# Moving the shared expert's weight load and reordering ranks, places and products in the projection stage of a hybrid encoder step

## What was changed

SyncE loads the shared expert's weights (two of 1 MB and two of 512 KB) behind the load of the residual of tile 1 and the stores of tile 0, where they were ahead of both. ScalarE makes their high parts one iteration later. TensorE issues rank 3 (`rank(LAST - 5)`) behind the turn of the last tile, the down product 0 and the last route, where it was ahead of them. VectorE makes the low part of up product 1 ahead of the last total, and the last norm right behind that total. `hidden(1)` goes ahead of `choose_experts(LAST - 1)`; the places 6, 7 and 8 each move ahead by one shared tile, so that place 8 stands ahead of `order_experts`; and `hidden(7)` goes ahead of `block_rows`. No operation is added or dropped.

```diff
+            def shared_weights():
+                sp.wait_ge(s_wlo, KD)
+                sp.wait_ge(s_ss, SUMS)
+                for half, src in enumerate((io.ws_gate, io.ws_up)):
+                    sp.dma_start(in_raw[:, :, D_EXP * half:D_EXP * (half + 1)],
+                                 src[0].rearrange("(k p) n -> p k n", p=P)).then_inc(s_wi, 16)
+                for k in range(2):
+                    sp.dma_start(dn_raw[:, k, :], io.ws_down[0, k * P:(k + 1) * P, :]).then_inc(s_wd, 16)
+
...
-            sp.wait_ge(s_wlo, KD)
-            sp.wait_ge(s_ss, SUMS)
-            for half, src in enumerate((io.ws_gate, io.ws_up)):
-                sp.dma_start(in_raw[:, :, D_EXP * half:D_EXP * (half + 1)],
-                             src[0].rearrange("(k p) n -> p k n", p=P)).then_inc(s_wi, 16)
-            for k in range(2):
-                sp.dma_start(dn_raw[:, k, :], io.ws_down[0, k * P:(k + 1) * P, :]).then_inc(s_wd, 16)
             for i in range(1, N_TILES):
                 sp.wait_ge(s_z, 2 * i)
                 sp.dma_start(res[:, :], io.resid[i * P:(i + 1) * P, :]).then_inc(s_res, 16)
                 finished(i - 1)
+                if i == 1:
+                    shared_weights()
...
-                if 2 <= i < 2 + len(SHARED):
-                    shared_high(i - 2)
+                if 3 <= i < 3 + len(SHARED):
+                    shared_high(i - 3)
...
             turn_hid(0)
-            rank(LAST - 5)
             turn_x(LAST)
             down(0)
             route(LAST)
+            rank(LAST - 5)
             turn_hid(1)
...
+            in_low(LAST + 2)
             total(LAST, 1)
-            in_low(LAST + 2)
+            norm(LAST)
             hidden(0)
             choose_experts(LAST - 2)
-            norm(LAST)
 
             hid_low(0)
             in_low(LAST + 3)
             choose_groups(LAST - 1)
+            hidden(1)
             choose_experts(LAST - 1)
             place(LAST - 6)
-            hidden(1)
...
             hid_low(3)
             in_low(LAST + 6)
             place(LAST - 3)
+            place(LAST - 2)
             hidden(4)
 
             hid_low(4)
             in_low(LAST + 7)
-            place(LAST - 2)
+            place(LAST - 1)
             hidden(5)
 
             hid_low(5)
             in_low(LAST + 8)
-            place(LAST - 1)
+            place(LAST)
             hidden(6)
             order_experts()
 
             hid_low(6)
             in_low(LAST + 9)
-            place(LAST)
+            hidden(7)
             block_rows()
-            hidden(7)
```

## The program it belongs to

```python
# token mixing, its end
mixed = jnp.concatenate([rms_norm(y_ssm, beta_ssm), rms_norm(y_conv, beta_conv)], axis=-1)
mix = mixed @ w_out
hp = layer_norm(DEEPNORM_ALPHA * hp + mp, ln1_g[i], ln1_b[i])      # and hs likewise
tokens = jnp.concatenate([hp.reshape(-1, D_MODEL), hs.reshape(-1, D_MODEL)], axis=0)
# routing
scores = jax.nn.sigmoid(h @ w_router); sel = scores + router_bias
# the 4 best of 8 groups by the sum of their two best, then the 6 best experts of those;
# the six scores are normalised to 2.5 in all
# experts: rows sorted by expert, each expert padded to blocks of 128 rows
hid = jax.nn.silu(xb @ w_gate[e]) * (xb @ w_up[e]); out = hid @ w_down[e]
# shared expert, added to the routed sum
shared = (jax.nn.silu(h @ ws_gate) * (h @ ws_up)) @ ws_down
```

## Where the time went without the edit

| what | before |
|---|---|
| median of three runs | 1440.94 us (1440.78 to 1444.27) |
| the profiled execution's own time | 1441.06 us |
| span of the profile | 1439.2 us |
| granted TensorE clock, mean | 0.948 of full speed |
| PE busy / DVE busy / ACT busy / POOL busy | 87% / 77% / 60% / 51% |
| largest share of the chain that ended last | DMA of the experts' up weights, 33% |

### One profiled run, no edit

How to read it: one execution, slowest core, us unless ns; L and a number is a source line. 1 busy time by engine, 2 the same in 40 slices (tenths; PEclk the granted TensorE clock), 3 DMA queues, 4 the chain that set the end, 5 groups by cost and what they waited for, 6 DMA issues and landing times.

```text
span 1439.2 us, 23624 instructions
## 1 busy us (share of the span) xinstructions
PE 1254.3 (87%) x6341; PEld 1065.2 (74%) x6341; DVE 1113.0 (77%) x1479; ACT 868.2 (60%) x1049; POOL 737.7 (51%) x585
## 2 busy tenths in 40 slices
PE   4789889877879969769999999999999999999930
PEld 3789889874768857658888887878878777787820
DVE  6926976763579966659999998899888979898828
ACT  7522112107355543258888888788878878787736
POOL 1017546510000136426888886778757667686710
PEclk9899999998989989989999999999999999999965
DMA  9332563458232234358989999999999999999676
GB/s 280 120 93 61 91 58 63 62 46 323 84 137 103 103 121 156 117 215 314 368 323 351 359 327 367 329 354 344 329 337 323 345 325 341 331 345 329 182 210 247
DMA packets 113892, 335.07 MB, mean 233 GB/s; under 512 B 30448, under 2 KB 61168, under 8 KB 89248
## 3 DMA queue, kind: packets, MB, share of 16 engines
q1 hardware_dynamic: 88928, 280.51, 55.4%
q0 software_dynamic: 24464, 53.72, 15.3%
q10 hardware_dynamic: 432, 0.07, 0.0%
HBM read 288.77 MB, written 70.61 MB: 250 GB/s over the span
## 4 chain that ended last, share of the span: by engine, by line
DMA 34%; PE 15%; DVE 3%; issue 1%; SPq 1%; ACT 1%; ACTq 1%; DVEq 0%; POOLq 0%
DMA rt_raw_up<-in_w_up_dram 33%; PE moe_p_gu L2289 9%; PE moe_p_dn L2301 4%; PE moe_p_tr L2313 1%; DVE rt_raw_up L2446 1%; DVE rt_raw_up L2447 1%; SPq L2018 1%; DMA rt_raw_up<-acc 1%; DVE moe_dn_l L2400 1%; ACT moe_dn_h L2140 1%; DVE rt_raw_up L2453 1%; DMA acc<-rt_raw_up,moe_idx_t 0%; DMA acc<-moe_y,moe_idx_t 0%; ACTq L2007 0%; PE moe_p_ht L2321 0%
## 5 line engine op out<-in xcount | busy, mean ns | idle before, releaser
L2369 DVE TENSOR_TENSOR moe_up_l<-rt_raw_up,moe_up_h 128x2048 fp32r<-128x2048 f32 x150 | 343.5, 2291 | 83.2 <-ACT moe_up_h L2086 82.9
L2086 ACT ACTIVATE moe_up_h<-rt_raw_up 128x2048 fp32r x150 | 287.5, 1918 | 44.0 <-DMA rt_raw_up<-in_w_up_dram 44.0
L2289 PE MATMUL moe_p_gu<-moe_up_h,moe_x_h 128*128 128x512 f32 x608 | 241.0, 396 | 5.7 <-DVE moe_x_l L2383 4.8
L2289 PE MATMUL moe_p_gu<-moe_up_h,moe_x_l 128*128 128x512 f32 x608 | 240.7, 396 | 0.0
L2289 PE MATMUL moe_p_gu<-moe_up_l,moe_x_h 128*128 128x512 f32 x608 | 240.5, 396 | 0.0
L2224 POOL DMA_INDIRECT moe_xg<-tok,moe_idx_g x76 | 183.3, 2412 | 60.3 <-POOL moe_idx_g L2221 38.9
L2236 POOL DMA_INDIRECT acc<-moe_y,moe_idx_s x72 | 169.9, 2359 | 61.6 <-POOL moe_idx_s L2233 56.0
L2400 DVE TENSOR_TENSOR moe_dn_l<-rt_raw_dn,moe_dn_h 128x2048 fp32r<-128x2048 f32 x74 | 168.8, 2281 | 1.2 <-ACT moe_dn_h L2140 1.1
L1379 POOL DMA_INDIRECT slots<-proj_pay,proj_dst x54 | 54.6, 1012 | 214.9 <-DVE proj_dst L1687 200.9
L2233 POOL COPY moe_idx_s<-keep_small 128x1 int32 (+1 forms) x72 | 115.3, 1601 | 55.7 <-ACT moe_y L2118 55.7
L2140 ACT ACTIVATE moe_dn_h<-rt_raw_dn 128x2048 fp32r x74 | 142.0, 1919 | 1.5 <-issue 1.5
(11 more groups left out here) (465 smaller groups left out, 2679.8 us busy)
## 6 DMA issues: line engine op xcount, KB each, us to landing
rt_raw_up<-in_w_gate_dram SPq DMA_DIRECT2D x64, 1024.0 KB, 9.3
rt_raw_up<-in_w_up_dram SPq DMA_DIRECT2D x64, 1024.0 KB, 21.6
rt_raw_dn<-in_w_down_dram SPq DMA_DIRECT2D x64, 1024.0 KB, 17.5
acc<-rt_raw_dn SPq DMA_DIRECT2D x18, 512.0 KB, 2.7
co_win<-in_w_in_dram SPq DMA_DIRECT2D x16, 512.0 KB, 5.1
rt_raw_up<-acc SPq DMA_DIRECT2D x12, 512.0 KB, 13.7
resid<-trunk_x SPq DMA_DIRECT2D x9, 512.0 KB
proj_res<-resid SPq DMA_DIRECT2D x9, 512.0 KB, 3.2
```

What stands on the lines that cost most here:

```text
L2086: act.activation(up_h[:, par, half, :, :], raw_up[:, bass.ds(slot, 1), half, :, :].rearrange("p a k n -> p (a k) n"), ACT.Copy).then_inc(u ...
L2289: mm = pe.matmul(p_gu[:, par, :].rearrange("p (a n) -> p a n", a=2), x, w, start=(i == 0), stop=(i == len(terms) - 1))
L2369: low = tt(up_l[:, par, half, :, :], raw_up[:, bass.ds(slot, 1), half, :, :].rearrange("p a k n -> p (a k) n"), up_h[:, par, half, :, :].b ...
```

## On the chip

Change in run time: -1.5%.

| what | before | changed |
|---|---|---|
| median | 1442.61 us (4 runs, 1440.78 to 1446.84) | 1421.12 us (4 runs, 1419.40 to 1425.05) |
| ratio to before | | 0.985, 95% interval 0.982 to 0.988 |
| the profiled execution's own time | 1441.06 us | 1425.05 us |
| span of the profile | 1439.2 us | 1423.2 us |
| granted TensorE clock, mean | 0.948 | 0.950 |

The change takes 21.5 us off the median. The projection stage alone is 21.8 us shorter (251.4 less 229.5), and the expert stage behind it is as long as before. The code ahead of the first row sums is the same in both kernels, yet it took 370.6 us in one profiled run and 376.4 in the other (370.6 to 377.4 in all runs of this study). For that reason the experiments are read in stretches that begin at those row sums.

The account below looks back on a forecast made before the run. The projection stage was taken to bound the gain, the expert stage moving along whole: 12 + 8 + 6.4 - 1 = 25.4 us, so 1440.9 becomes 1415.5 us, range 1409 to 1424.

Parts of the forecast that it names:

- The main cause: TensorE's wait of 11.02 us for the residual of tile 1 goes: 11.0 us and 1 us for the slow restart, 12.
- The reason given for it: Residual of tile 1 is issued behind 3 MB of shared weights, at 389.01, and ScalarE gets it at 398.74.
- the strongest way to a slower kernel: Residual of tile 2 queues behind the 3 MB, so the 11 us return one tile later: 1443 us; slower chance 0.02.
- The other half of that way: Each late place stalls TensorE and its clock falls, which eats the other gains; part of the 1443 us case.
- The second pair of waits: TensorE's waits for up product 1's low part, 2.55 us, and rank 3's for place 2, 6.88 us: 8 of 9.4 gained.
- the third wait: Last scatters, idle 6.39 us behind the ordering of experts, run back to back: 6.4 us, nothing more for hidden 7.
- The price of the late places: Places 6 to 8 delay three hidden products by about 0.8 us each, partly hidden behind the scatters: 1 us subtracted.

## Review

### Why the prediction was right, and where its sum was not

"The stage" is here the stretch from the first row-sum matmul of the projection stage to ScalarE's first instruction of the expert stage, 251.4 us before and 229.5 after. Hidden 0 to 8 are the hidden products of the nine tiles of the shared expert, each timed where ScalarE takes the turned product.

The forecast was 1415.5 us, faster by 25.4; measured were 1421.12 us, faster by 21.5. Of the 5.6 us between, 1.7 are the median of the kernel before, which was 1440.94 us when the forecast was made and 1442.61 with one more run. The other 3.9 are in the sum.

**The main cause, as forecast.** Most of the gain, 12 to 13 of 21.5 us, is the order of two loads. The shared weights stood ahead of the residual of tile 1 in SyncE's list, 3 MB ahead of 512 KB. TensorE stood still for 11.02 us and then restarted at 0.43 us from matmul to matmul in place of 0.23. With the weights' load alone put ahead again the wait is 11.21 us and the stage 13.3 us longer, of which 1.6 are a second fall of the clock later on. The forecast counted 12 us. The Trainium skill (TensorE: Matmul & The Clock Gate, "Wait — 56ns, not 53.3ns?") states 426.7 and 215.7 ns from start to start for 512 columns at 1.2 and 2.4 GHz; this case's 0.43 us agrees, its 0.23 us is a little longer.

**The reason given for it was only part of the reason.** The forecast put the wait down to the 3 MB that were on their way when the residual was issued. That makes 6.5 us: the residual reached ScalarE 9.7 us after its issue (389.01 to 398.74), against 3.2 in the changed kernel. The larger part, 9.6 us, is that it was issued late. VectorE's total, for which the residual's load waits, was done at 379.4, but the weights ahead of it in the list wait for the last row sums, which TensorE ended at 385.95, and their four issues took another 3 us. The changed kernel issues the residual 8.8 us after the first row sums, the kernel before 18.4. With the later issue alone gone, TensorE's wait would by estimate have been 11.0 - 9.6 = 1.4 us, and with the 3 MB alone out of the way 11.0 - 6.5 = 4.5 us; no run moved only one of the two.

**The 3 MB did not hurt one tile later.** The forecast named this as the strongest way to a slower kernel. The residual of tile 2 does queue behind the weights, and ScalarE waits 5.33 us for it, but TensorE has the products of that tile ahead of it and shows no wait. The other half of that way, that the late places stall TensorE and its clock falls, came in part: TensorE waits 1.29, 0.66 and 0.89 us for hidden 4, 5 and 6, but the granted clock from 508 to 574 us is 1.00.

**The second pair of waits, as forecast.** The forecast counted 8 of the 9.4 us that TensorE waited for the low part of up product 1 (2.55 us) and for the key of place 2 (6.88 us, ahead of rank 3), since rank 3 would still wait a little. It waits 1.52 us, and rank 4 another 0.88. With that order put back the stage is 8.1 us longer (7.3 at hidden 6, before a fall of the clock adds to it).

**The step that failed: the third wait.** The forecast said that with place 8 ahead of the ordering the scatters run back to back, worth 6.4 us, less 1 us for hidden products that wait for late places, and that hidden 7 adds nothing since both waits end in the last turn of the lists. Of the 5.4 us that leaves, about 0.9 came. Hidden 6 to the start of the experts is 38.5 us before and 34.1 after, 4.4 us less; from hidden 3 to hidden 6 the changed kernel needs 3.5 us more (30.5 against 27.0). Three things were wrong in it:

- The price of the late places was 3.5 us and not 1. A place of 3 us can start only when its rank is done, behind the next up product, so it held up hidden 4, 5 and 6, and TensorE with them (1.29, 0.66 and 0.89 us seen as waits). With the three places alone put back hidden 6 came 3.3 us earlier again.
- The limit moved off the scatters. They do run back to back, but the list gather then waits 5.41 us for the block rows on VectorE, and the lists, once landed, wait for TensorE to finish up product 8. That path runs through hidden 7. With hidden 7 alone put behind the block rows the stage is 3.7 us longer (2.4 of wait and about 1.5 of a fall of the clock behind it); with the places alone put back it is 0.5 us longer. The forecast had given 6.4 us to the places and none to hidden 7.
- The forecast had no term for the stage's end. In seven of eight traces it is set not by the last shared product but by GpSimd, whose queue must be empty: the two gathers of the first token blocks, and then 2.7 to 2.9 us. (With the places put back SyncE, behind the last shared product, was through 0.7 us after GpSimd, and this is the 0.5 us above.) Moved ahead, the gathers ran against the last two stores of shared products, of 512 KB each, and their packets took 6.6 us, against 5.3 before and 4.2 with the places put back. With the last stores held until they had landed they took 4.8 us and the experts started 2.2 us earlier. That two streams meet like this agrees with the Trainium skill (DMA: Bandwidth & Descriptors, "SWDGE vs HWDGE vs iDMA"): transfers issued by GpSimd and by SyncE go through different queues inside the same engines, which take turns between them.

**Putting back one part at a time gives 25.6 us in all** (13.3, 8.1, 0.5 and 3.7), more than the 21.8 us of the whole stage. Each of these four kernels, and the kernel before, has one fall of the clock late in the stage (seven or eight matmuls in a row at 0.43 us, about 1.5 us), and the changed one has none. The sum counts this loss several times and the whole only once, which by estimate makes about 3 of the 3.8 us between them; the rest was not taken apart.

**What stays open.** Why the clock fell behind a wait of 1.65 us in two kernels (with the load and with the order put back) and not behind the same wait in three others was not tried. Putting the three hidden products ahead of the late places took the three waits away but brought only 1.2 us: TensorE then waited 2.85 us for the ordering in place of 1.66 and lost about 1.5 us of clock behind it. No run tried an order that avoids both.

### What to carry to other kernels

A small load that the next step needs goes ahead of a large one that has a tile of slack. In a list that is worked through in order, what the entry ahead waits for can cost more than its size, here 9.6 against 6.5 us: so ask of each entry when it may go out, and what stands behind it. The wait that the new order moves to the next tile costs nothing if the engine that matters has work there. When a wait is taken away, ask what stands next on the same path, here VectorE's order, TensorE's program order and the queue of gathers, before the whole of it is counted; a step put in front of a shared wait may be worth nothing and its neighbour, counted as nothing, may be worth the gain. Work that waits for another engine's result should not be put in front of work on which that engine itself waits.

### What the runs showed of the hardware

- GpSimd was through with the stage 2.7 to 2.9 us after the last packet of its gathers (the end of its drain in the trace's records) in all eight traces, and in seven the next stage followed on that: ScalarE's last copy ended 4.0 us ahead of the next stage in the kernel before and 6.1 in the changed kernel. With the places put back it ended 1.8 us ahead, and SyncE, through 0.7 us after GpSimd, was the last.
- The gathers of two token blocks took 4.2 and 4.8 us from first to last packet when stores moved 132 KB and nothing in that time, and 5.3 to 6.6 us when stores moved 512 to 908 KB.
- TensorE's granted clock fell to its lower level (1.2 of 2.4 GHz) behind waits as short as 1.65 us: with ranks and low part put back eight matmuls in a row started 0.43 us apart, and the clock was 0.66 over 5 us. It did not fall behind the same wait (1.65 to 1.66 us) in the changed kernel, with hidden 7 put back and with the stores held.

```profile
583.15 0.48 PE L1545 MATMUL proj_pt<-rt_raw_dn 64*128 64x128 f32 x2 [1.65 <-DVE rt_raw_dn L1743]
...
585.06 0.63 PE L1414 MATMUL proj_po<-proj_wd_h,proj_hid_l 128*128 128x512 f32 x1
585.49 0.63 PE L1414 MATMUL proj_po<-proj_wd_h,proj_hid_h 128*128 128x512 f32 x1
```

- The part of the program ahead of the change, the same in all kernels, took 370.6 to 377.4 us in eight profiled runs, and the expert stage behind it 813.8 to 818.0 us. Differences of 2 us between kernels can be read in a stretch and not in one total.
